# Up projection: the 138-column steps directly behind the 512-column steps of the same weights

### What does this kernel compute?

```python
h    = rmsnorm(x, norm_ffn_g)
up   = h @ w_up                                  # (tokens, 2 * 2816)
upc  = causal_depthwise_conv_width_3(up)         # along the tokens
gate, val = split(upc)
x    = x + (silu(gate) * val) @ w_down
y    = rmsnorm(x, norm_final_g)
new_conv_ffn = last two rows of up of each sequence
```

### Which lines change?

`S(j)` is gone. In the second half of the tokens (`pr` = 1), in step `h` = 1, each 512-column matmul is followed at once by the 138-column matmul that uses the same weight slice; it writes the bank that `S` used to write. That bank pair is now taken between the gate and the value group of the second half. ScalarE's `s0(0, .)` and some `st` and `ut` of VectorE in the first three blocks change places with their neighbours.

```diff
--- before.py
+++ after.py
@@ -545,26 +545,24 @@
                 for i in range(NCH):
                     if h2col(i) < c0 + 512 and h2col(i) + CHUNKS[i][0] - col0(i) > c0:
                         e.wait_ge(s_m[2], n8(i, 7))
+            small = pr == 1 and h == 1
+            if small and gv == 0:
+                take(pair(("S", j)), s_sr, 3 * j + 3)
+                if j == 0:
+                    e.wait_ge(s_m[2], n8(LAST, 7))
             wv = wring[j % NW].rearrange("p (k n) -> p k n", k=8)
             for k in range(8):
                 ins = e.matmul(ps[:, b, :], lhsT=wv[:, k, 128 * gv:128 * gv + 128], rhs=h2T[:, k, c0:c0 + 512],
                                start=(k == 0), stop=(k == 7))
+                if small:
+                    last = e.matmul(ps[:, bank["S", j], 138 * gv:138 * gv + 138], lhsT=wv[:, k, 128 * gv:128 * gv + 128],
+                                    rhs=h2T[:, k, 4 * OW:4 * OW + 138], start=(k == 0), stop=(k == 7), skip_group_check=True)
             ins.then_inc(s_U, 1)
+            if small and gv == 1:
+                last.then_inc(s_S, 1)
             turn["U"] += 1
             if h == 1:
                 UPC[j, pr, gv] = turn["U"]
-
-        def S(j):
-            b = pair(("S", j))
-            take(b, s_sr, 3 * j + 3)
-            if j == 0:
-                e.wait_ge(s_m[2], n8(LAST, 7))
-            wv = wring[j % NW].rearrange("p (k n) -> p k n", k=8)
-            for gv in range(2):
-                for k in range(8):
-                    ins = e.matmul(ps[:, b, 138 * gv:138 * gv + 138], lhsT=wv[:, k, 128 * gv:128 * gv + 128],
-                                   rhs=h2T[:, k, 4 * OW:4 * OW + 138], start=(k == 0), stop=(k == 7), skip_group_check=True)
-            ins.then_inc(s_S, 1)
 
         def d_bank(s, n):
 
@@ -616,14 +614,13 @@
         va(5,0); va(5,1); B(5,2,'g'); B(5,3,'c'); cv(5,2); cv(5,3); B(5,3,'i'); B(5,3,'g'); ce(5,2); ce(5,3); O(4,0); va(5,2); va(5,3); O(4,1)
         O(4,2); O(4,3); O(4,4); O(4,5); O(4,6); O(4,7); U(0,0,0,0); U(0,0,0,1); O(5,0); O(5,1); O(5,2); N(2,4); O(5,3); U(0,0,1,0); U(0,0,1,1)
         O(5,4); O(5,5); O(5,6); O(5,7); U(1,0,0,0); U(1,0,0,1); U(1,0,1,0); U(1,0,1,1); U(2,0,0,0); N(2,5); U(2,0,0,1); U(2,0,1,0); U(2,0,1,1)
-        U(0,1,0,0); U(0,1,0,1); U(0,1,1,0); U(0,1,1,1); S(0); U(1,1,0,0); U(1,1,0,1); U(1,1,1,0); U(1,1,1,1); S(1); U(2,1,0,0); U(2,1,0,1)
-        U(2,1,1,0); U(2,1,1,1); S(2)
+        U(0,1,0,0); U(0,1,0,1); U(0,1,1,0); U(0,1,1,1); U(1,1,0,0); U(1,1,0,1); U(1,1,1,0); U(1,1,1,1); U(2,1,0,0); U(2,1,0,1); U(2,1,1,0)
+        U(2,1,1,1)
         for j in range(NJ0, NJ):
             for pr in range(2):
                 for gv in range(2):
                     U(j, pr, gv, 0)
                     U(j, pr, gv, 1)
-            S(j)
         for db in range(8):
             down(0, db, 0, KLEAD)
         for db in range(8):
@@ -828,7 +825,7 @@
         bc(5,1); bg(5,1); tab_root(); rt(2,3); bc(5,2); lr(5,0); lr(5,1); tab_silu(); sl(5,0); bg(5,2); sl(5,1); yc(5,2); bc(5,3); yc(5,3); bg(5,3)
         ys(5,2); ys(5,3); tab_root(); lr(5,2); lr(5,3); tab_silu(); sl(5,2); sq(2,4,0); sl(5,3); sq(2,4,1); uc(0,0,0); tab_root(); rt(2,4)
         tab_silu(); ug(0,0); sq(2,5,0); uc(0,0,1); sq(2,5,1); uc(1,0,0); uc(1,0,1); ug(1,0); tab_root(); rt(2,5); uc(2,0,0); uc(2,0,1); uc(0,1,0)
-        tab_silu(); ug(2,0); uc(0,1,1); sr(0,0); sr(0,1); sr(0,2); s0(0,0); s0(0,1); ug(0,1); uc(1,1,0); sf(0); uc(1,1,1); sr(1,0); sr(1,1); sr(1,2)
+        tab_silu(); ug(2,0); uc(0,1,1); sr(0,0); sr(0,1); sr(0,2); ug(0,1); s0(0,0); s0(0,1); uc(1,1,0); sf(0); uc(1,1,1); sr(1,0); sr(1,1); sr(1,2)
         ug(1,1); s0(1,0); s0(1,1); uc(2,1,0); sf(1); uc(2,1,1); sr(2,0); sr(2,1); sr(2,2); ug(2,1); s0(2,0); s0(2,1)
         for j in range(NJ0, NJ):
             uc(j, 0, 0)
@@ -1096,8 +1093,8 @@
         xa(4,2); fi(5,2); fi(5,3); xa(4,3); xa(4,4); xa(4,5); xa(4,6); xa(4,7); ut(0,0,0,1); xa(5,0); ss(2,4); ut(0,0,0,2); xa(5,1); xa(5,2)
         xa(5,3); m2(4,0); m2(4,1); m2(4,2); m2(4,3); m2(4,4); m2(4,5); m2(4,6); m2(4,7); ut(0,0,1,1); ut(0,0,1,2); xa(5,4); xa(5,5); xa(5,6)
         xa(5,7); ut(1,0,0,1); ut(1,0,0,2); ss(2,5); ut(1,0,1,1); ut(1,0,1,2); m2(5,0); m2(5,1); m2(5,2); m2(5,3); m2(5,4); m2(5,5); m2(5,6); m2(5,7)
-        ut(2,0,0,1); ut(2,0,0,2); ut(2,0,1,1); ut(2,0,1,2); ut(0,1,0,1); ut(0,1,0,2); ut(0,1,1,1); st(0,0,1); ut(0,1,1,2); st(0,0,2); st(0,1,1)
-        ut(1,1,0,1); st(0,1,2); ut(1,1,0,2); ut(1,1,1,1); ut(1,1,1,2); st(1,0,1); st(1,0,2); st(1,1,1); st(1,1,2); ut(2,1,0,1); ut(2,1,0,2)
+        ut(2,0,0,1); ut(2,0,0,2); ut(2,0,1,1); ut(2,0,1,2); ut(0,1,0,1); ut(0,1,0,2); ut(0,1,1,1); ut(0,1,1,2); st(0,0,1); st(0,0,2); st(0,1,1)
+        ut(1,1,0,1); st(0,1,2); ut(1,1,0,2); ut(1,1,1,1); ut(1,1,1,2); st(1,0,1); st(1,0,2); st(1,1,1); ut(2,1,0,1); st(1,1,2); ut(2,1,0,2)
         ut(2,1,1,1); ut(2,1,1,2); st(2,0,1); st(2,0,2); st(2,1,1); st(2,1,2)
         for j in range(NJ0, NJ):
             for pr in range(2):
```

### What does the profiler show before the change?

How to read it: one execution, slowest core, us unless ns; L and a number is a source line. 1 busy time by engine, 2 the same in 40 slices (tenths; PEclk the granted TensorE clock), 3 DMA queues, 4 the chain that set the end, 5 groups by cost and what they waited for, 6 DMA issues and landing times.

```text
span 786.2 us, 14803 instructions; the slowest of 8 cores (780.3 to 786.2 us)
## 1 busy us (share of the span) xinstructions
PE 748.2 (95%) x4947; PEld 405.3 (52%) x4947; DVE 552.2 (70%) x717; ACT 380.2 (48%) x566; POOL 262.1 (33%) x316
## 2 busy tenths in 40 slices
PE   1999899999999999999999999999999999999994
PEld 0576565656556643544544544544544444444674
DVE  3747376767784778999899899899899415333544
ACT  2428678765854654555555555555555202111122
POOL 5024353442434442543443443443443300000001
PEclk9999999999999999999999999999999999999998
DMA  8999464554795940431231131131131570504113
GB/s 200 172 199 218 156 175 136 154 167 131 144 210 128 231 151 28 64 58 32 33 59 31 33 60 32 31 60 32 29 58 29 124 253 1 186 13 150 55 58 130
DMA packets 47897, 82.79 MB, mean 105 GB/s; under 512 B 9536, under 2 KB 32576, under 8 KB 47680
## 3 DMA queue, kind: packets, MB, share of 16 engines
q1 hardware_dynamic: 40912, 56.00, 24.6%
q0 software_dynamic: 6624, 25.69, 19.5%
q10 hardware_dynamic: 288, 0.16, 0.1%
HBM read 79.92 MB, written 19.71 MB: 127 GB/s over the span
## 4 chain that ended last, share of the span: by engine, by line
PE 84%; DMA 5%; SPq 4%; DVE 3%; issue 3%; ACT 1%; DVEq 1%; ACTq 0%
PE ps L550 38%; PE ps L588 21%; PE ps L444 11%; PE ps L526 8%; SPq L1347 3%; PE ps L565 3%; DMA arena<-arena 3%; PE ps L487 2%; DMA arena<-xt 2%; DVE arena L914 1%; DVE arena L903 1%; PE ps L509 0%; PE ps L502 0%; DVEq L1442 0%; DVE arena L927 0%
## 5 line engine op out<-in xcount | busy, mean ns | idle before, releaser
L550 PE MATMUL ps<-arena 128*128 128x512 bf16 x1408 | 308.4, 378 | 2.9 <-DVE arena L914 1.2
L1026 DVE SCALAR_TENSOR_TENSOR arena<-ps,arena 128x1020 f32<-128x1020 f32 x176 | 222.4, 1277 | 31.1 <-ACT arena L749 21.9
L550 PEld LDWEIGHTS ps<-arena 128*128 128x128 bf16 x1408 | 135.0, 97 | 166.1 <-issue 4.4
L444 PE MATMUL ps<-arena 128*128 128x384 bf16 (+1 forms) x960 | 160.5, 322 | 6.7 <-DVE arena L903 4.8
L588 PE MATMUL ps<-arena 128*128 128x512 bf16 (+2 forms) x880 | 162.6, 347 | 0.0
L1257 POOL TENSOR_TENSOR arena<-arena 128x1020 bf16<-128x1020 f32 x44 | 103.7, 2357 | 123.0 <-DVE arena L1026 113.1
L749 ACT ACTIVATE arena<-ps,arena 128x1020 f32<-128x1020 f32 x88 | 97.7, 1110 | 92.6 <-PE ps L550 89.9
L444 PEld LDWEIGHTS ps<-arena 128*128 128x128 bf16 x960 | 91.6, 99 | 67.8 <-issue 16.0
L588 PEld LDWEIGHTS ps<-arena 128*128 128x128 bf16 x880 | 85.8, 98 | 75.8 <-issue 0.7
L1043 DVE TENSOR_TENSOR arena<-ps,arena 128x512 f32<-128x512 f32 (+2 forms) x40 | 24.4, 610 | 92.4 <-PE ps L588 92.4
L790 ACT ACTIVATE arena<-arena 128x512 f32<-128x512 f32 (+2 forms) x40 | 22.6, 566 | 127.3 <-DVE arena L1043 127.3
(11 more groups left out here) (93 smaller groups left out, 599.0 us busy)
## 6 DMA issues: line engine op xcount, KB each, us to landing
arena<-xt SPq DMA_DIRECT2D x20, 768.0 KB, 8.2
arena<-wup POOLq DMA_DIRECT2D x22, 512.0 KB, 5.5
x2d<-arena SPq DMA_DIRECT2D x10, 768.0 KB, 4.0
arena<-arena SPq DMA_DIRECT2D x64, 97.8 KB, 2.9
arena<-x2d SPq DMA_DIRECT2D x3, 2048.0 KB, 21.3
yt<-arena SPq DMA_DIRECT2D x6, 1024.0 KB, 4.1
arena<-wdn POOLq DMA_DIRECT2D x11, 512.0 KB, 5.4
arena<-winb POOLq DMA_DIRECT2D x4, 768.0 KB, 24.5
```

What stands on the lines that cost most here:

```text
L444: ins = e.matmul(ps[:, b, 0:n], lhsT=wt[:, k, off:off + 128], rhs=hT[i % 2][:, k, 0:n], start=(k == 0), stop=(k == 7))
L550: ins = e.matmul(ps[:, b, :], lhsT=wv[:, k, 128 * gv:128 * gv + 128], rhs=h2T[:, k, c0:c0 + 512], start=(k == 0), stop=(k == 7))
L1026: e.scalar_tensor_tensor(out=ac, in0=ps[:, b:b + 2, k:k + OW], scalar=wf(j, gv, k), in1=ac, op0=ALU.mult, op1=ALU.add).then_inc(s_ut, 1)
```

### What were the times without the change?

| | before |
|---|---|
| time, median of 3 runs | 787.47 us (787.17 to 787.59) |
| the profiled execution's own time | 787.94 us |
| span of the slowest core (of 8: 780.3 to 786.2) | 786.2 us |
| PE busy | 748.2 us, 95% |
| DVE busy | 552.2 us, 70% |
| L550, 128x512 matmuls, x1408 | 308.4 us, 378 ns each |
| L565, 128x138 matmuls, x352 | 223 ns each |
| mean granted TensorE clock | 0.996 |

### What was predicted before the run?

The prediction took TensorE to limit the up projection. It counted +0.4 us for 352 pairs of short and long steps and nothing for bank waits or later act rows, and forecast 787.9 us, range 786.6 to 790.6.

### What happened to the run time?

New time over old: 1.0022, so close to no change.

| | before | after |
|---|---|---|
| median of 22 runs, side by side | 787.94 us | 790.12 us |
| ratio, undisturbed runs | | 1.0022, interval 1.0012 to 1.0032 |
| profiled execution: own time, span | 787.94, 786.2 us | 788.57, 787.0 us |
| spans of the eight cores | 780.3 to 786.2 us | 781.7 to 787.0 us |
| mean granted clock | 0.995 to 0.996 | 0.994 to 0.996 |

The change made the kernel slower by 0.2%. Executions in which the cores of a die ran at a lower clock are left out of the ratio.

A forecast was written before the change was run, and what follows sets the result against it.

The forecast's parts named there:

- the likeliest case: Whole kernel: time within 0.2% of before, chance 0.55, against 0.12 for faster and 0.33 for slower by over 0.2%.
- Nothing is saved, because only the order changes: Up projection: no matmul or column removed, still 80 weight loads per block, little but the columns themselves to save.
- The loads lag by 10 ns per short step, and may make the long step wait: Up projection: loads start 70 ns apart while short matmuls keep 60 ns, so a long step might wait for its load.
- the strongest way to slower: Up projection: each long step behind a short one waits for its load, 352 x 10 ns = 3.5 us, so 791.0 us.
- 0 to 5 ns for each pair of a short and a long step: Up projection: cost of hiding the long step's load behind a short step, 352 pairs, likeliest 1 ns each, +0.4 us.
- The new order of banks causes no wait: Up projection, PSUM banks: VectorE has read the reused bank at about 445.5, TensorE takes it at 446.2 us; 0.7 us stays.
- the last block's rows for the down projection come later: End of the up projection: act rows of the last block come 1 us later, which the down projection covers.

### Why the range held and the reasons behind it did not

The prediction said 787.9 us with a range to 790.6, and gave no change the best chance. Measured were 790.12 against 787.94 us, ratio 1.0022 (1.0012 to 1.0032): slower, just over the 0.2% that divided the cases. The range held, and the likeliest case did not come true.

**The main cause.** The up projection became longer by 1.08 to 1.21 us on every core (302.64 us before, between 303.72 and 303.85 after), by spacing and by waits. The spacing: in the changed kernel a short step (138 columns) is followed by the next step after 62.8 ns, against 60.0 ns when short steps stand in a row. Over 352 short steps that is 1.0 us; long steps (512 columns) save 0.2 to 0.3 us of it, so 0.67 to 0.80 us remain. The waits: TensorE stood 0.14 us in the first and 0.28 us in the third block of weights for a PSUM bank that VectorE was still reading. With the short steps put back into rows of eight, and all else as changed, short steps took 60.0 ns, the second wait was gone, and the stretch took 302.79 us.

The 2.8 ns do not come from the weights, the bank or the alternation as such, but from the activation columns: a short step that begins at column 2040 stands right behind a long one that has just read columns 1530 to 2041 of the same slice. With only the activation slice of an extra step moved by four, 59.4 ns were measured instead of 62.8; with only its weights moved, 62.9. An extra step of 128 columns in the same place took 58.7 ns from column 2040 and 55.4 from column 2050. Real short steps whose weights and activations were both four slices further on took, together with their long step, 275.9 ns instead of 278.4; before the change it was 275.9 (60.0 and 215.9).

**Nothing is saved, because only the order changes: right.** The two kernels run the same 4,947 matmuls and 4,947 weight loads. A load directly behind a step with the same weights is not dropped, and long steps take 215.9 ns before and 215.6 to 215.7 after on average, waits left out.

**The loads lag by 10 ns per short step, and may make the long step wait: wrong.** The prediction divided the time of 16 loads by 16 and got 70 ns, though the first of them stood behind a long step. By the start times each load begins 1 to 2 ns after the matmul ahead of it and keeps pace. Nor is there a floor: with steps of 64 columns, each with a new load, matmuls started 29 ns apart. So what the prediction named as the strongest way to slower, 3.5 us by waiting for loads, could not happen by that mechanism. The page "TensorE: Matmul & The Clock Gate" of the Trainium skill, section "Back-to-back issue gap", gives a sustained 81 ns for 128 columns with their loads and 131 ns for 512. No stream here shows either: about 55 to 59 ns and 215 to 219 ns were measured, and the measurement decides. The same section's formula for a single matmul, columns / 2.4 + 2.5 ns, gives an estimate of 60 ns for 138 columns, and the row of before agrees with it at 60.0.

**0 to 5 ns for each pair of a short and a long step, likeliest 1 ns, 0.4 us in all: the term of the sum that was mis-sized.** It measured 2.8 ns on the short step and, with what the long steps save, 1.9 to 2.3 ns per pair: 0.67 to 0.80 us. The term had been sized by the loads, which cost nothing.

**The new order of banks causes no wait: right in the steady state, wrong at the start.** The last long group of a block now takes the bank of its first group. The prediction left 0.7 us between VectorE's reading and that moment, and 0.66 us were measured, with some luck: it put the group 11.06 us behind the start of its block, where the distances of before give 10.84 and the trace 10.86. In the first blocks, which the prediction did not work out, VectorE was behind with the groups before, and TensorE stood 0.14 and 0.28 us for a bank: 0.42 us of the time, in a term that was put at nothing. That the last block's rows for the down projection come later cost nothing, as predicted: 173.58 us from the first down matmul to the end in both kernels.

**The range was in part luck.** It was wide enough because of loads that do not lag; the columns and the waits of the first blocks, which made the time, stood in no term of it.

**What stays open.** The stretches account for 1.1 to 1.2 us, and the ratio means 1.7 us with an interval from 0.9 to 2.5. A second comparison of the same two kernels gave 1.0006 (0.9990 to 1.0022). The cores reach the start of the stretch between 303.9 and 309.8 us within one execution, five times the effect, so the rest may be noise; no run shows another cause. Why the place of the columns matters is not settled either. The page "SBUF — State Buffer" of the Trainium skill, section "Door 1: The DMA port swizzle", says that SBUF, the memory from which TensorE reads its operands here, has lines of 16 bytes and that an access which crosses to a new line pays. The traces agree that such lines count: of extra steps that begin at columns 2042, 2044, 2046 and 2048, those are cheap (1.7 to 2.6 ns over their columns) that begin in the line behind the one in which the long step ended, and the others dear (4.9 to 6.7). But a new line is not what costs here. Dear is a start in the line that has just been read, and starts at columns 2018 and 2034, both 4 bytes past the beginning of a line in the first slice, cost 2.2 and 5.3 ns. Of 49 values from seven start columns and seven slices, three do not fit this reading, and no run moved the end of the long step.

### What carries over to other kernels?

Putting matmuls with the same weights next to each other saves nothing where each still has its own load and the loads already hide: first see in the trace whether start-to-start distances are above the columns' own time. When a matmul stream is within a few ns of that time, order and the first column of each operand are what is left, some 3 ns per step: here a step was dear that began where the step before it had just stopped reading. Interleaving also finishes the long group later, by the short steps in between (0.44 us here), and whoever reads it is later by as much; work that out for the first blocks too, where the reader is behind. An effect of 0.15% is better read from the start times of one engine over the stretch that changed, core by core, than from the times of whole executions. Look there for single large distances before taking a mean: in the plain sum of the long steps, 281.54 us before and 281.48 after, a wait of 0.28 us was hidden.

### What was unexpected of the hardware?

The cost of a step beside its columns was not constant in any stream. In the rows of 138-column steps before the change it went 59, 62, 59, 59, 60, 62, 59, 59 ns over the eight slices, in every block; long steps had 215 ns with single ones of 216 to 219 at fixed slices. Weight loads of 97 ns each ran behind matmuls that started every 29 ns, so several overlapped, or their recorded length is not the time by which they hold up the array. And in one place of the changed kernel two kinds of cores differed: 303.72 us on some, 303.85 on others, from a long step to a short one 215.3 against 215.8 ns.
